# Cache copies, output weights and the first pair's weights are issued in another order in an eight-core mixer layer

## The chip, the cores and the metric

The program runs on all 8 cores of one Trainium2 chip, the same code on each. The metric is the device time of the slowest core in microseconds, as a median of several executions. A profile is taken of one execution, and its page is that of the slowest core, here core 3.

Engines: TensorE (PE; its weight loads are PEld), VectorE (DVE), ScalarE (ACT), GpSimd (POOL) and SyncE (SP). SP, ACT and POOL also issue DMA transfers, each in the order of its own program.

## What is computed

One decoder layer: an input projection, three dilated attention patterns for 12 heads, a convolution module, gates, an output projection and two norms. Beside the activations, it returns new caches. The part of the reference that the change moves most is the cache of the decoded samples, which is the old cache shifted by four rows:

```python
h = rms_norm(x, norm_pre)
z = jnp.einsum('btd,de->bte', h, w_in)
q, k, v, g_att, c_a, c_b, g_conv = jnp.split(z, SPLIT_POINTS, axis=-1)
att = attend(q, k, v).reshape(N, T, D_ATTN)      # three dilated windows, merged
u = c_a * jax.nn.sigmoid(c_b)
c = depthwise_causal_conv(jnp.concatenate([conv_prefix, u], axis=1), conv_dw_w, conv_dw_b)
c = jax.nn.silu(layer_norm(c, conv_ln_g, conv_ln_b))
c = jnp.einsum('btc,ce->bte', c, conv_pw_w) + conv_pw_b
mix = jnp.concatenate([att * jax.nn.silu(g_att), c * jax.nn.silu(g_conv)], axis=-1)
y = jnp.einsum('bte,ed->btd', mix, w_out)
out = x + rms_norm(y, norm_post)
...
kv_s.append(jnp.concatenate([buf, kvs], axis=1)[:, kvs.shape[1]:])
```

## The kernel before

Each core has half a prompt (1024 rows of its own, `xo`, and the 1024 rows before them, `xc`) and four sample sequences of four tokens. Products are in bf16 with sums in float32.

A planner written in Python makes one list of steps, `S`. Then every engine walks through this list and emits its own part of each step, with waits on semaphores. So the order of the list is the order on every engine and on every queue; a step that waits holds back what stands behind it on that engine alone.

The stages are these. *First stage*: 17 tiles of x are loaded by SP (line 1086), normalised and transposed, and a table `fill` puts projection products of the first head pair behind certain tiles (line 662); the rest of these products follows in a list (line 682). *Six head pairs*: the attention of pair p (scores, exponentials, values) is woven with the products of pair p + 1 (Q, KC, KO, VO, VC and so on) by `weave`. KO and VO products are evicted into a ring of three staging tiles `st`, stored to `kvo` from there by ACT (line 1416) and cast for the attention. KVS does the same for the samples' rows, stored to `kvs` (line 1412). VO and VC also go through a scratch in device memory (`bw`) and are read back in two other orders by SP (`v2`, `v3`, lines 1097 and 1101). *Last pair*: the attention is woven with the inputs of the convolution (`conv_in`, with `ccr`, four loads of cached rows by SP, line 1105). *Gates* (CG), *taps* of the convolution, *layer norm* and *pointwise* product, then the *output* product of 9 tiles by 4 banks. From the taps on, the samples' attention runs beside it; its cache tiles `kbs` and `vbs` are loaded by POOL (line 1733).

Each product is 16 matmuls of up to 512 columns (lines 1139 and 1142). Input weights are loaded by POOL with a cast, 30 units of two transfers (line 1712), into a ring of three slots; a unit is loaded into the next slot of the ring when the one there is done with. The first units are q, k, v and g of pair 0, in this order. The output weights come as two halves of four transfers each, one half ahead of the last pair and one ahead of the taps (line 1718); they take the place of the transposed x tiles.

The cache copies go from device memory to device memory on SP's queue, 64 transfers of up to 128 rows (line 1092). The planner appends 4 and 5 of them at two places of each pair, 4 after the last pair, and whatever is left after the last output tile:

```python
    def copy_some(k):
        for _ in range(k):
            if bg:
                add("copy", at=bg.pop(0), done=d_kvs.next())
```

## Time and profile before

| | us |
|---|---|
| median of 3 runs | 1534.37 |
| lowest and highest | 1533.0 and 1542.78 |
| span of the profiled execution, slowest core (3) | 1524.5 |
| span of its fastest core (7) | 1472.1 |
| TensorE busy in core 3's span | 1050.5 |
| VectorE, ScalarE busy | 458.3, 354.7 |

The span runs from the first to the last instruction of the core; the median holds the time around it as well. GB/s in the profile counts the bytes that a core's DMA engines landed: a copy between two places of device memory is read and written there, and a load with a cast to half the size is read at twice of what lands. The line on HBM gives reads and writes by the instructions' own account.

### The profile page before, as it was taken

What the parts mean: (1) busy time and instruction counts of PE and PEld (TensorE: products, weight loads), DVE (VectorE), ACT (ScalarE), POOL (GpSimd) and SP (SyncE); (2) the same over time, 40 slices, a digit from 0 to 9 for tenths busy, and PEclk for the clock granted to TensorE, in tenths of its full rate; (3) what the DMA queues carried; (4) which work ended last, traced back from release to release, by engine and by line L of the source; (5) the groups of instructions that cost most, each with busy time, mean ns of one, the idle gap of its engine ahead of it and who ended that gap; (6) DMA issues with size and microseconds to landing.
All of it is one profiled execution on the core that took longest, in us unless ns stands there. A gap on an engine that the chain in (4) does not pass through costs nothing.

```text
span 1524.5 us, 21690 instructions; the slowest of 8 cores (1472.1 to 1524.5 us)
## 1 busy us (share of the span) xinstructions
PE 1050.5 (69%) x8688; PEld 676.4 (44%) x8688; DVE 458.3 (30%) x619; ACT 354.7 (23%) x639; POOL 74.4 (5%) x143
## 2 busy tenths in 40 slices
PE   1789995795689659957978860997685279996000
PEld 1457574563456346736555630553353144442000
DVE  2551241333133214332224210345134523432000
ACT  3662331131123112221223110221123522221000
POOL 1000000000000000000000100001011011100000
PEclk9999998898889889988989985998799589998555
DMA  9663529597969695978697799573944277762999
GB/s 236 200 185 98 121 65 177 132 165 167 168 150 177 141 201 117 220 143 215 107 244 182 156 156 222 70 225 49 186 84 84 60 148 173 179 178 46 151 166 286
DMA packets 59749, 237.52 MB, mean 156 GB/s; under 512 B 5410, under 2 KB 31298, under 8 KB 52435
## 3 DMA queue, kind: packets, MB, share of 16 engines
q1 hardware_dynamic: 13859, 152.35, 40.4%
q0 software_dynamic: 19408, 62.40, 28.1%
q10 hardware_dynamic: 26384, 21.39, 4.5%
q8 instruction: 71, 1.16, 0.3%
q14 instruction: 27, 0.22, 0.1%
HBM read 270.82 MB, written 128.36 MB: 262 GB/s over the span
## 4 chain that ended last, share of the span: by engine, by line
PE 50%; DMA 21%; DVE 7%; ACT 5%; issue 4%; another core or an unknown queue 3%; ACTq 0%; DVEq 0%; SPq 0%; POOL 0%; POOLq 0%
PE bank L1142 18%; PE bank L1139 12%; PE bank L1332 8%; DMA kvs<-st 8%; DMA kvo<-st 6%; PE bank L1266 3%; DMA xt<-xo 2%; DMA kbs<-ckv 2%; PE bank L1187 2%; DMA vscr<-Vn 1%; DVE hb L1549 1%; DMA V<-vscr 1%; ACT junk L1393 1%; DVE ad L1599 1%
## 5 line engine op out<-in xcount | busy, mean ns | idle before, releaser
L1142 PE MATMUL bank<-hTo,wbf 128*128 128x512 bf16 (+1 forms) x1728 | 291.4, 319 | 48.5 <-ACT st L1364 47.7
L1139 PE MATMUL bank<-wbf,hTo 128*128 128x256 bf16 (+1 forms) x1728 | 206.1, 282 | 19.9 <-ACT kTn L1421 19.9
L1142 PEld LDWEIGHTS bank<-hTo,wbf 128*128 128x128 bf16 x1728 | 130.7, 99 | 183.1 <-issue 69.5
L1139 PEld LDWEIGHTS bank<-wbf,hTo 128*128 128x128 bf16 (+1 forms) x1728 | 170.7, 100 | 47.8 <-issue 21.1
L1139 PE MATMUL bank<-wbf,hTc 128*128 128x256 bf16 x768 | 94.7, 290 | 59.6 <-ACT st L1364 59.6
L1433 ACT ACTIVATE Pt<-bank 128x512 bf16<-128x512 f32 (+2 forms) x132 | 73.3, 559 | 226.8 <-DVE bank L1587 219.0
L1587 DVE SCALAR_TENSOR_TENSOR bank<-bank,Tt 128x512 f32<-128x512 f32 (+2 forms) x132 | 84.5, 647 | 115.7 <-PE bank L1166 69.8
L1139 PEld LDWEIGHTS bank<-wbf,hTc 128*128 128x128 bf16 x768 | 79.5, 104 | 74.3 <-issue 60.9
L1142 PE MATMUL bank<-hTc,wbf 128*128 128x512 bf16 x384 | 87.2, 381 | 0.0
L1599 DVE RECIPROCAL ad<-ad 128x256 f32<-128x256 f32 x48 | 83.0, 1738 | 0.0
L1364 ACT ACTIVATE st<-bank 128x512 f32<-128x512 f32 x48 | 28.7, 598 | 227.8 <-DMA kvs<-st 86.8
L1712 POOL DMA_DIRECT2D wbf<-win x60 | 31.9, 538 | 967.7 <-PE bank L1142 577.2
L1332 PE MATMUL bank<-hTc,mixT 128*128 128x512 bf16 (+1 forms) x288 | 72.4, 396 | 5.8 <-DVE mixT L1677 5.8
L1332 PE MATMUL bank<-hTo,mixT 128*128 128x512 bf16 (+1 forms) x288 | 69.5, 385 | 0.0
L1266 PE MATMUL bank<-upb,Dg 128*128 128x512 bf16 x248 | 62.2, 407 | 0.0
L1187 PE MATMUL bank<-Pt,onesb 128*128 128x128 bf16 (+1 forms) x360 | 55.7, 224 | 0.0
L1304 PE MATMUL bank<-qs_all,kts 128*128 128x4 bf16 x336 | 12.5, 165 | 62.5 <-DVE kts L1660 55.9
L1142 PEld LDWEIGHTS bank<-hTc,wbf 128*128 128x128 bf16 x384 | 37.1, 99 | 40.4 <-issue 0.7
L1684 DVE TENSOR_TENSOR yo<-bank,gpost 128x512 f32<-128x512 f32 (+1 forms) x36 | 24.8, 689 | 99.5 <-ACT junk_o L1478 92.8
L1499 DVE CAST Vn<-st 128x512 bf16<-128x512 f32 x24 | 10.3, 427 | 144.0 <-ACT st L1364 144.0
L1487 DVE SCALAR_TENSOR_TENSOR sg<-sg,bank 128x512 f32<-128x512 f32 x24 | 16.5, 688 | 115.1 <-ACT sg L1358 115.1
L1229 PE MATMUL bank<-identb,hb 128*128 128x128 bf16 (+1 forms) x272 | 22.3, 247 | 40.4 <-DVE hb L1549 40.4
(145 smaller groups left out, 1096.7 us busy)
## 6 DMA issues: line engine op xcount, KB each, us to landing
kvs<-ckv SPq DMA_DIRECT2D x60, 1536.0 KB, 34.0
wbf<-win POOLq DMA_DIRECT2D x60, 512.0 KB, 14.3
kvo<-st ACTq DMA_DIRECT2D x48, 256.0 KB, 3.7
kbs<-ckv POOLq DMA_DIRECT2D x28, 384.0 KB, 6.2
vbs<-ckv POOLq DMA_DIRECT2D x28, 384.0 KB, 8.6
xt<-xo SPq DMA_DIRECT2D x8, 1024.0 KB, 13.6
xt<-xc SPq DMA_DIRECT2D x8, 1024.0 KB, 7.1
xr<-xo SPq DMA_DIRECT2D x8, 1024.0 KB, 10.6
```

The source lines that it names most:

```text
L1139: ins = h.matmul(bk(s.b)[0:n, dst:dst + 256], src[:, k, t0:t0 + n], wbf[w.j][:, k, :], start=(k == 0), stop=(k == 15), skip_group_check=many)
L1142: ins = h.matmul(bk(s.b)[:, dst:dst + n], wbf[w.j][:, k, coff:coff + 128], src[:, k, t0:t0 + n], start=(k == 0), stop=(k == 15), skip_grou ...
L1187: ins_ = h.matmul(part(bk(b)), lhs, mov, start=(b not in begun), stop=True, skip_group_check=True)
L1229: ins = h.transpose(bkb(s.b + q)[:, kk * 128:kk * 128 + rows], hb[s.ti % 3][0:rows, 128 * k:128 * k + 128], identb[0:rows, 0:rows])
L1266: ins = h.matmul(bk(s.b), Dg[:, k, :], upb[s.cc][:, t0 + k:t0 + k + 512], start=(k == 0), stop=(k == 30))
L1332: ins = h.matmul(bk(s.b)[0:s.rows, :], mixT[:, c, t0:t0 + s.rows], wo[c // 8][:, c % 8, 512 * s.n4:512 * s.n4 + 512], start=(c == 0), stop ...
L1364: h.activation(st[s.i], bk(s.b), AF.Copy).then_inc(s.out[0], 1)
L1433: h.activation(Pt[s.pi][:, 0:n], bk(s.b)[:, 0:n], AF.Exp).then_inc(s.P[0], 1)
L1587: h.scalar_tensor_tensor(v, v, SCALE, t, ALU.mult, ALU.add).then_inc(s.bias[0], 1)
L1599: h.reciprocal(v, v).then_inc(s.out[0], 1)
L1684: h.tensor_tensor(yo[s.o.i][0:s.rows, 512 * s.n4:512 * s.n4 + 512], bk(s.b)[0:s.rows, :], gpost[0:s.rows, 512 * s.n4:512 * s.n4 + 512], AL ...
L1712: h.dma_start(out=wbf[s.j][:, 8 * q:8 * q + 8, :], in_=win_d[s.u, :, 2048 * q:2048 * q + 2048].rearrange("p (k c) -> p k c", k=8)).then_in ...
```

## The change

Four things change. A counter of matmul columns is kept over the products (`after_product`), and each time it passes a limit (15,000 from the fifth x tile on, 28,000 from the first pair on) one copy is appended, which waits on SP for the product before the present one. A copy is cut into pieces of 4096 bytes (`max_dma_last_dim`); up to now its pieces had 49,152. The output weights are eight steps of one transfer each, put between the steps of the last pair and of the samples' attention. The first pair's units come as k, v, q, g, the table `fill` is filled from the second tile on, and a weight slot is filled again when its own unit is done with, not in the order of a ring; `v2` and `v3` of the first pair both follow the write of its second quarter.

```diff
+    def after_product(cols, mark):
+        pace["marks"].append(mark)
+        if pace["every"]:
+            pace["cost"] += cols
+            if pace["cost"] >= pace["every"] and bg:
+                pace["cost"] -= pace["every"]
+                add("copy", at=bg.pop(0), done=d_kvs.next(), after=pace["marks"][-2:-1])
...
-        units += [("q", p, p), ("k", p, 6 + p), ("v", p, 12 + p), ("g", p, 18 + p)]
+        units += [("k", p, 6 + p), ("v", p, 12 + p), ("q", p, p), ("g", p, 18 + p)] if p == 0 else [("q", p, p), ("k", p, 6 + p), ("v", p, 12 + p), ("g", p, 18 + p)]
...
-            j, need = wring.next()
+            need = slot_free[j]
...
+        after_product(sum(16 * (n if coff is not None else 256) for (_, n, _, coff, _) in parts), s.pe)
...
-            if q == 0:
+            if q == (p == 0):
                 t = add("v3", p=p, vw=(d_vw.now(), d_vx.now()), after=V_free)
...
-    fill = {4: [Q(0, 0)], 5: [Q(1, 0)], 6: [KO(0, 0)], 7: [KO(0, 1)], 8: [Q(0, 1), Q(1, 1)], 9: [QS(0), KO(0, 2)], 10: [KO(0, 3)],
-            11: [KT(0), KT(1)], 12: [VO(0, 0)], 13: [KC(0, 0)], 14: [KC(1, 0)], 15: [VO(0, 1)], 16: [VO(0, 2)]}
+    fill = {1: [KO(0, 0)], 2: [VO(0, 0)], 3: [KO(0, 1), Q(0, 0)], 4: [VO(0, 1), Q(1, 0)], 5: [KO(0, 2), VO(0, 2)], 7: [KO(0, 3), VO(0, 3), Q(0, 1)],
+            8: [Q(1, 1), BW(0, 2)], 9: [QS(0), KT(0), BW(0, 3)], 10: [KT(1), VC(0, 0)], 11: [KVS(0)], 12: [VC(0, 1), KC(0, 0)], 13: [KC(1, 0), BW(0, 0)],
+            14: [VC(0, 2), KS(0)], 16: [KC(0, 1)]}
     for it in range(NT + 2):
+        if it == 4:
+            copy_rate(15000)
...
-    for f in [BW(0, 2), KC(0, 1), KC(1, 1), VO(0, 3), VC(0, 3), BW(0, 3), KVS(0, True), KS(0), VC(0, 2), VC(0, 1), BW(0, 1), VC(0, 0, True), BW(0, 0)]:
+    for f in [KC(1, 1, True), VC(0, 3, True), BW(0, 1)]:
...
+    copy_rate(28000)
     for p in range(6):
...
-            copy_some(4)
...
-            copy_some(5)
...
-            w = add("wo", half=0, after=(pe_proj.now(), v_hth.now()))
+            for q in range(4):
+                ci.insert(5 + 7 * q, wo_quarter(0, q, hTc_free))
...
+                after_product(16 * CH[ci][1], s.pe)
...
+            after_product(8192, s.pe)
...
-    w = add("wo", half=1, after=cg_end)
+    for q in range(4):
+        CS.insert(3 + 7 * q, wo_quarter(1, q, cg_end))
...
-    copy_some(len(bg))
+    assert not bg
...
+                e.wait_all(s.after)
+                h.dma_start(out=kvs_d[b, r0:r0 + nr, :], in_=ckv_d[b, 4 + r0:4 + r0 + nr, :],
+                            max_dma_last_dim=4096).then_inc(s.done[0], 16)
```

## Rows read from the trace of the kernel before

**Rows 1.** The page: span, TensorE's busy tenths in 40 slices, memory traffic.

```profile
span 1524.5 us, 21690 instructions; the slowest of 8 cores (1472.1 to 1524.5 us)
...
PE   1789995795689659957978860997685279996000
...
HBM read 270.82 MB, written 128.36 MB: 262 GB/s over the span
```

**Rows 2.** The chain of waits: shares by line; start us, us, what.

```profile
by line: PE bank L1142 18.4%; PE bank L1139 11.8%; PE bank L1332 8.4%; DMA kvs<-st 8.1%; DMA kvo<-st 6.1%; issue 4.5%; PE bank L1266 3.3%; another core or an unknown queue 3.2%; DMA xt<-xo 2.3%; DMA kbs<-ckv 2.1%; PE bank L1187 2.0%; DMA vs
...
243.07 30.84 DMA kvs<-st
...
338.04 26.11 DMA kvo<-st
...
488.64 23.96 DMA kvo<-st
...
547.10 25.44 DMA kvs<-st
...
901.22 48.85 another core or an unknown queue
...
1073.27 20.50 DMA kbs<-ckv
```

**Rows 3.** DMA issues: line, queue, count, KB each, median us to landing.

```profile
kvs<-ckv SPq DMA_DIRECT2D x60, 1536.0 KB, 34.0
...
kvo<-st ACTq DMA_DIRECT2D x48, 256.0 KB, 3.7
...
hTc<-wout POOLq DMA_DIRECT2D x4, 1024.0 KB, 50.3
...
convs<-cconv ACTq DMA_DIRECT2D x4, 52.0 KB, 2.6
```

**Rows 4.** Timeline of the issuing queue SP at the end.

```profile
1406.82 0.34 SPq L1123 DMA_DIRECT2D ys<-yo  x1
1407.21 13.81 SPq L1092 DMA_DIRECT2D kvs<-ckv  x15
```

**Rows 5.** Stretches of core 3: us, engines busy, clock, DMA share, GB/s.

```profile
0.00:45.00 45.00, 8.07 (x68) 7.01 (x68) 12.41 (x17) 16.51 (x20) 4.25 (x15) 1.00 0.95 240
...
45.00:154.00 109.00, 93.04 (x799) 67.79 (x800) 45.70 (x52) 52.48 (x76) 2.11 (x4) 0.97 0.55 154
...
442.00:589.00 147.00, 115.70 (x924) 80.16 (x923) 44.33 (x53) 31.97 (x58) 4.21 (x8) 0.88 0.82 166
...
1165.00:1240.00 75.00, 27.94 (x306) 17.29 (x303) 37.94 (x58) 32.38 (x46) 6.40 (x12) 0.63 0.42 84
...
1240.00:1406.00 166.00, 146.05 (x1032) 71.53 (x1030) 53.74 (x92) 36.94 (x95) 14.88 (x27) 0.96 0.61 143
...
1410.00:1450.00 40.00, 0.00 (x0) 0.00 (x0) 0.00 (x0) 0.00 (x0) 0.00 (x0) 0.50 1.01 165
...
1450.00:1490.00 40.00, 0.00 (x0) 0.00 (x0) 0.00 (x0) 0.00 (x0) 0.00 (x0) 0.50 0.95 159
...
1495.00:1524.00 29.00, 0.00 (x0) 0.00 (x0) 0.00 (x0) 0.00 (x0) 0.00 (x0) 0.50 0.92 298
```

**Rows 6.** Stretches of core 2, same columns.

```profile
1410.00:1450.00 40.00, 0.00 (x0) 0.00 (x0) 0.00 (x0) 0.00 (x0) 0.00 (x0) 0.50 1.05 172
1450.00:1490.00 40.00, 0.00 (x0) 0.00 (x0) 0.00 (x0) 0.00 (x0) 0.00 (x0) 0.50 0.94 157
```

**Rows 7.** Cores: span in us, mean granted clock.

```profile
core 2: 1493.2 us, clock 0.871
```

**Rows 8.** Timeline of TensorE around the start of attention.

```profile
124.48 7.07 PE L1142 MATMUL bank<-hTc,wbf 128*128 128x512 bf16 x32
...
154.35 3.62 PE L1142 MATMUL bank<-hTo,wbf 128*128 128x512 bf16 x16
```

**Rows 9.** Line 1733 from 1165 to 1406 us: count, duration, first and last.

```profile
L1733 POOL DMA_DIRECT2D kbs<-ckv x15: 527/533/577, 1167.9 to 1348.7; - x15
```

More of the change, by code:

```diff
@@ L294, in add, with copy_rate @@
         return s
+    bg = [(b, r0, min(128, 2044 - r0)) for b in range(4) for r0 in range(0, 2044, 128)]
+    pace = {"every": 0, "cost": 0, "marks": []}
+    def copy_rate(every):
+        pace["every"] = every
+    def after_product(cols, mark):
[5 more added lines that the diff above has]
+                add("copy", at=bg.pop(0), done=d_kvs.next(), after=pace["marks"][-2:-1])
     bank_free = [()] * 8
@@ L333, in load_unit @@
             U[name, p] = w
-    for _ in range(3):
-        load_unit()
+    for j in range(3):
+        load_unit(j)
     pj = Ring(2)
@@ L346, in project @@
         for w in last:
-            wring.freed[w.j] = (s.pe,)
+            slot_free[w.j] = (s.pe,)
+        after_product(sum(16 * (n if coff is not None else 256) for (_, n, _, coff, _) in parts), s.pe)
         return s
     def done_with(last):
-        for _ in last:
-            load_unit()
+        for w in last:
+            load_unit(w.j)
     tiles = [("o", 128 * i, 128) for i in range(8)] + [("s", 0, 16)] + [("c", 128 * i, 128) for i in range(8)]
@@ L546, in f @@
         def f():
-            s = add("bw", p=p, q=q, ready=(D[2 * p].vos[2 * q - 3] if q >= 2 else D[2 * p].vcs[2 * q]))
+            s = add("bw", p=p, q=q, ready=(D[2 * p].vos[2 * q - 3] if q >= 2 else D[2 * p].vcs[2 * q + (p == 0)]))
             s.done = (d_vx if q == 0 else d_vw).next()
@@ L651, in attention @@
         return out, later
-    bg = [(b, r0, min(128, 2044 - r0)) for b in range(4) for r0 in range(0, 2044, 128)]
-    def copy_some(k):
-        for _ in range(k):
-            if bg:
-                add("copy", at=bg.pop(0), done=d_kvs.next())
-    fill = {4: [Q(0, 0)], 5: [Q(1, 0)], 6: [KO(0, 0)], 7: [KO(0, 1)], 8: [Q(0, 1), Q(1, 1)], 9: [QS(0), KO(0, 2)], 10: [KO(0, 3)],
-            11: [KT(0), KT(1)], 12: [VO(0, 0)], 13: [KC(0, 0)], 14: [KC(1, 0)], 15: [VO(0, 1)], 16: [VO(0, 2)]}
+    fill = {1: [KO(0, 0)], 2: [VO(0, 0)], 3: [KO(0, 1), Q(0, 0)], 4: [VO(0, 1), Q(1, 0)], 5: [KO(0, 2), VO(0, 2)], 7: [KO(0, 3), VO(0, 3), Q(0, 1)],
+            8: [Q(1, 1), BW(0, 2)], 9: [QS(0), KT(0), BW(0, 3)], 10: [KT(1), VC(0, 0)], 11: [KVS(0)], 12: [VC(0, 1), KC(0, 0)], 13: [KC(1, 0), BW(0, 0)],
+            14: [VC(0, 2), KS(0)], 16: [KC(0, 1)]}
     for it in range(NT + 2):
+        if it == 4:
+            copy_rate(15000)
         if it < NT:
@@ L763, in conv_in, with wo_quarter, f @@
         return out
+    wo_done = [None, None]
+    def wo_quarter(half, q, after):
+        def f():
+            w = add("wo", half=half, q=q, after=after)
+            w.done = wo_done[half] = d_wo[half].next()
+        return f
     th_free = [(), (), ()]
@@ L779, in build @@
             weave(F, A)
-            copy_some(4)
             weave([KT(2 * n), KT(2 * n + 1), KVS(n, True), KS(n)] + V_steps(n), after_A)
             flush()
-            copy_some(5)
         else:
             C_free = (pe_kt.now(), pe_ks.now(), v_cast.now(), *(g.now() for g in d_st))
-            w = add("wo", half=0, after=(pe_proj.now(), v_hth.now()))
-            w.done = [d_wo[0].next() for _ in range(4)][-1]
-            wo_done = [w.done]
-            F += conv_in()
+            hTc_free = (pe_proj.now(), v_hth.now())
+            ci = conv_in()
+            for q in range(4):
+                ci.insert(5 + 7 * q, wo_quarter(0, q, hTc_free))
+            F += ci
             weave(F, A)
-            copy_some(4)
             later = after_A
@@ L1057, in build @@
         C[ci] = cload(*CT[ci])
-    w = add("wo", half=1, after=cg_end)
-    w.done = [d_wo[1].next() for _ in range(4)][-1]
-    wo_done.append(w.done)
     M = []
@@ L1715, in pool_program @@
                 e.wait_all(s.after)
-                for q in range(4):
-                    c0 = 8 * s.half + 2 * q
-                    h.dma_start(out=wo[s.half][:, 2 * q:2 * q + 2, :],
-                                in_=wout_d[128 * c0:128 * c0 + 256, :].rearrange("(c p) n -> p c n", p=128)).then_inc(s.done[0], 16)
+                q = s.q
+                c0 = 8 * s.half + 2 * q
+                h.dma_start(out=wo[s.half][:, 2 * q:2 * q + 2, :],
+                            in_=wout_d[128 * c0:128 * c0 + 256, :].rearrange("(c p) n -> p c n", p=128)).then_inc(s.done[0], 16)
             elif s.kind == "pw":
```

5 lines of the change are left out of this document (2 added, 3 removed).

## The prediction

> **What bounds the kernel now.** I read the page first: TensorE is idle in the last three of its 40 slices [rows 1], so the span ends without arithmetic. Next the chain of waits, because it says what the arithmetic before that tail waited for. Its shares by line name two groups: stores of 16 KB to `kvs` (8.1% of the span, 123 us) and stores of 256 KB to `kvo` (6.1%, 93 us), five long waits of the one and four of the other, two of each in [rows 2]. Then one wait of 48.85 us and one of 20.50 us on `kbs`. These are small transfers: the median `kvo` store lands in 3.7 us [rows 3], so what is waited for is not their own size.
>
> The timeline of the issuing queue says where the tail is from: the last `ys` store goes out at 1406.82 us and 15 cache copies follow it at once [rows 4]; they run alone to the end of the span, 1524.5 us. One copy is 1536 KB (1.573 MB), read from device memory and written to it, 64 in all, and the median one takes 34.0 us because four or five are issued together [rows 3].
>
> Last the table by stretches, for the resource behind all this. From 1410 to 1450 us nothing but copies runs: core 3 moves 165 GB/s, core 2 172 [rows 5, 6]. Each byte counts twice for the memory, so a core takes 330 and 344 GB/s of it; from 1450 to 1490 it is 318 and 314. Mean 326. After core 2 has ended (at 1493.2 us, [rows 7]) core 3 moves 298, 596 for the memory [rows 5]: its own engines could do more, so I take 326 for a core's part of a memory that cores share. The whole program reads 270.82 and writes 128.36 MB per core, 399.2 MB [rows 1]. At 326 GB/s that is 1224 us of the 1524.5. So the kernel has two clocks: TensorE's chain and the memory, and the change touches both.
>
> **The change part by part.** *Copies.* They leave the bursts and the tail and are issued one at a time, each behind a wait for the product before the one that triggers it. A full product is 16 x 512 = 8192 columns. At 15,000 columns a copy: some 20 full products from the fifth tile of the first stage give 10 copies. At 28,000: a head pair has 25 full products and two small ones, 205,824 columns, 7.35 copies (9 before); the last pair with the convolution's inputs 6.1; the gates 2.4; the taps 4.8; the output products take the last 4 within their first 13 of 36. The tail goes: end at 1410 (1406.8 and some 3 us for the `ys` store, as the small `convs` transfers land in 2.6; [rows 3, 4]) in place of 1524.5, 114 us.
>
> *4 KB descriptors.* The waits on stores last as long as the burst does: the `kvo` store that the chain names at 338.04 us waits 26.11 us, against 3.7. With one copy of 4 KB pieces in flight it shares with a copy that is over sooner. A copy in the crowd takes some 9.4 us (3.15 MB on both sides, at 335 GB/s); cut into 384 pieces over 16 engines that is 24 pieces of 0.39 us each. A 256 KB store is 16 pieces of 1 KB per engine; taking turns, it needs 16 x 0.39 = 6 us above its 3.7 us. The staging ring has three slots and a product lasts 3.5 us, some 10 us of cover, so a wait of 0 to 7 us is left at each of nine places: I take 3, 27 us of the 217. Bounds: 0 and 63.
>
> *Output weights in eight loads.* Four loads of 1024 KB stood in one row ahead of later loads on POOL's queue, median 50.3 us to landing [rows 3]. Spread between other work, the 20.50 us wait on `kbs` falls to about 5. The 48.85 us wait is for `ccr`, on SP's queue behind five copies; now one copy can stand ahead of it, 9.4 us, and PE has about two products of cover, 7 us: some 3 us, at four places, 12. Gain 15 + 37 = 52 us (bounds 30 and 65).
>
> *K and V first.* Six of the eight products that stood behind the first stage move into it. Attention starts at 154.35 us, the eight take the 28 to 30 us from 124.48 on [rows 8]. Of it 21 us would go if the stage had room; its TensorE is busy 93.0 of 109 us [rows 5], so at most 16. But x loads share SP's queue with copies: each copy issued ahead of one costs it up to 9.4 us. Eight copies precede the last x load. Price: 0 to 75 us; I take what the memory's sum below gives. With the products go eight `kvo` stores and four scratch writes on ACT's queue; their 3 MB are in that sum either way. The refill of slots by their own unit costs nothing: the first slot that frees is still q's, behind QS at the tenth tile.
>
> *What is queued behind the new waits.* SP's queue carries the x, T, `V2`, `V3`, `ccr` and `xr` loads and the y stores. A copy that waits for a product holds them all, but the product is one behind PE's present one, so the hold is a product or two (3.5 to 8 us) and all of these loads have more ahead of them except `ccr` and the x loads, counted above. POOL and ACT get no new waits.
>
> **The two sums.** *TensorE's side:* 1524.5 - 114 - (217 - 27) - 52 - 16 = 1152 us, if the memory gives all that is asked. *Memory's side:* from 1165 us on (layer norm, pointwise, output) the stage is paced by vector work and products, and takes 75 + 166 us. Core 3 moves 84 x 75 = 6.3 and 143 x 166 = 23.7 MB there [rows 5]; 15 `kbs` loads [rows 9] and as many of `vbs`, 384 KB each, are read at twice their landed size, 11.8 MB more; with four copies of 3.15 MB, 54 MB. The other 345 MB must pass before: 345 / 0.326 = 1058 us. 1058 + 241 + 4 (end of stores) = 1303 us. The larger sum decides. I check it by one pair: 442 to 589 us, core 3 moves 166 x 147 = 24.4 MB; with the second side of 9 copies (14.2) and of eight weight loads of 512 KB (4.2) 42.8 MB, 291 GB/s. With 7.35 copies (11.6 MB) it is 21.8 + 11.6 + 4.2 = 37.6 MB, 115 us at 326, while its TensorE side is 147 less its two store waits, 23.96 and 25.44 [rows 2], 98. So pairs become 115 us, bounded by memory, and the first stage (27.6 MB landed, 5.2 for weights' second side, 31.5 of copies, 64 MB) 197 us in place of 154. I add 15 us for the first 45 us, where the core is at 240 GB/s, and for stretches that don't fill it: 1318 us of span, and with the 9.9 us between span and median (1534.37 - 1524.5) **1328 us**.
>
> The weak number is 326. The Trainium skill, "HBM Reference", section "Specifications (TRN2)", gives each of two cores that share a memory about 358 GB/s when both stream. By it the sum would be 345 / 0.358 = 964, and 964 + 241 + 4 + 15 + 10 = 1234 us. The copy-only stretch here is below it, at 326.
>
> **Rivals.** *A. The memory gives more than 326.* For it: core 3 alone took 596, and small pieces may mix reads and writes better than 48 KB ones. Against: two cores together held 314 to 344 in 80 us. From 345 / (1152 - 241 - 4 - 15) = 387 GB/s on TensorE's side decides, 1152 + 10 = 1162 us; half way to it, at 356, it is 345 / 0.356 + 245 + 15 + 10 = 1239. Chance 0.15, 1160 to 1245 us. The skill's page above lies in this case.
>
> *B. The waits come back behind steady copies.* If x loads pay 75 us and stores, `V3`, T and `ccr` 15 us each time, the pairs are 130, not 115: 5 x 15 + 25 (first stage over 197) + 20 = 120 more, 1448. Also where the 4 KB limit doesn't take, since a store then takes turns with 48 KB pieces as now. For it: everything lands late as soon as copies are in flight, the `hTc` loads at 50.3 us too [rows 3]. Against: that was beside bursts of five. Chance 0.12, 1400 to 1490.
>
> *C. Slower: a 4 KB piece has a price of its own.* All copies share one ring per engine: 64 x 24 = 1536 pieces. From the first copy (about 50 us) to 1524 us there are 1474 us, so above 0.96 us a piece, 23 us a copy, the copies end later than now. At 1.1 us: 50 + 1690 = 1740. The trace has no such piece between two places of device memory; nearest are 52 KB `convs` rows that land in 2.6 us as a whole [rows 3], and 0.39 us is what the bandwidth allows. So the bounds are 0.22 (a copy at the 298 GB/s of core 3 alone, 5.3 us) and 0.39 us, far from 0.96, and I take 0.39. Chance 0.04.
>
> *D. No change within 1%:* memory saturated all along already, the copies only displace other work. It would need 399 MB / 1524 us = 262 GB/s to be the ceiling; 326 was seen. Chance 0.02.
>
> **Numbers.** Forecast 0.67, A 0.15, B 0.12, C 0.04, D 0.02. Own range of the forecast 1260 to 1390 (326 taken as 344 or 314, with 0 to 35 us of stalls). The 8-in-10 range leaves out the lower part of A, the upper part of B, C and D: 1235 to 1430 us. One per cent, 15 us, is about what a measurement of this kernel tells from no change: faster by over 1% 0.94 (forecast, A, B), within 1% 0.02, slower 0.04.
>
> **What would show it.** Right: last copy landed before 1230 us, end within 15 us of the last output product; no store wait over 10 us in the chain; pairs of 112 to 120 us with about 150 GB/s landed and the DMA share near full; attention starting at 175 to 205 us; first copies under 15 us each. Wrong: pairs near 100 us with copies landing in 5 to 7 us (A); long waits on x, T or `V3` in the chain (B); copies above 20 us with no backlog (C). The forecast falls if the memory's ceiling with small pieces is not the one that 48 KB pieces showed.

## The result

The changed kernel takes 1442.75 us (median of 4 runs, 1435.02 to 1478.68), the kernel before 1537.28 beside it: a ratio of 0.937, 95% interval 0.9325 to 0.9415. It is faster by 6%, where 1328 us, 13%, were forecast; the time lies above the stated range, where rival B had put it (1400 to 1490). In some executions the cores of one die show a lower granted clock than the others (in that of 1478.68 us 0.82 to 0.84 against 0.88 to 0.90): the medians and ranges here hold them, the ratios and their intervals leave them out, so two medians can differ where two ratios don't. The profiled execution took 1440.08 us, its slowest core, 0, 1438.2.

These lines of the page after answer to [rows 1]; in each row of digits a slice is 36 us.

```profile
span 1438.2 us, 21740 instructions; the slowest of 8 cores (1382.4 to 1438.2 us)
...
PE   1835437598997898799799889495856771489896
...
DMA  9886756976796789688878879796599992699961
...
HBM read 270.82 MB, written 128.36 MB: 278 GB/s over the span
```

The three idle slices at the end are gone. In their place TensorE is about half idle in slices 3 to 6 and in slice 8, in the first stage and at the start of the attention, and again between slices 26 and 31, in the last pair and the taps. (The idle slices 34 and 35 are layer norm and pointwise product, which were like this before.) The bytes are the same to the last digit, so the change only moved them.

SP's timeline at the end, which answers to [rows 4] (start us, us, engine, line, operation):

```profile
1324.59 0.77 SPq L1113 DMA_DIRECT2D kvs<-ckv  x1
...
1434.90 0.34 SPq L1145 DMA_DIRECT2D ys<-yo  x1
```

The last copy goes out 110 us before the last store and not behind it; the output's own products set the end.

The chain of waits after (start us, us, what), which answers to [rows 2]; the first line gives the shares by line from the page.

```profile
PE bank L1164 17%; PE bank L1161 17%; DMA kbs<-ckv 8%; PE bank L1354 6%; DMA kvo<-st 6%; DMA ccr<-cconv 5%; DMA xt<-xc 5%; DMA xt<-xo 3%; DMA vscr<-Vn 3%; PE bank L1209 2%; PE bank L1288 2%; DMA V<-vscr 2%; DMA y<-yo 2%; ACT junk L1415 1%; DVE ad L1621 1%
```

```profile
123.27 28.30 DMA xt<-xc
...
424.23 15.86 DMA kvo<-st
...
557.26 12.69 DMA kvo<-st
...
894.80 31.48 DMA ccr<-cconv
...
969.09 19.45 DMA ccr<-cconv
...
1000.66 15.47 DMA ccr<-cconv
...
1096.37 25.12 DMA kbs<-ckv
...
1139.89 28.91 DMA kbs<-ckv
```

The long waits on `kvs` stores are gone, and the `kvo` waits are shorter: 9.9 to 15.9 us in place of 19 to 26. But `ccr` takes 66 us in three waits where it took 48.85 in one, `kbs` is 8% of the chain where it was 2.1%, and loads of x are 8% where `xt<-xo` was 2.3%. The chain counts a transfer from its issue to its landing. TensorE itself stood idle for `ccr` 40.8 us in three waits, before 49.2 in one, and for `kbs` 51.6 us, before 28.3.

DMA issues (line, queue, count, KB each, median us to landing), against [rows 3]:

```profile
kvs<-ckv SPq DMA_DIRECT2D x60, 1536.0 KB, 16.8
...
kvo<-st ACTq DMA_DIRECT2D x48, 256.0 KB, 7.6
kbs<-ckv POOLq DMA_DIRECT2D x28, 384.0 KB, 11.6
...
xt<-xc SPq DMA_DIRECT2D x8, 1024.0 KB, 21.4
...
hTc<-wout POOLq DMA_DIRECT2D x4, 1024.0 KB, 30.7
```

Two lines of the kernel before, which [rows 3] leave out:

```profile
kbs<-ckv POOLq DMA_DIRECT2D x28, 384.0 KB, 6.2
...
xt<-xc SPq DMA_DIRECT2D x8, 1024.0 KB, 7.1
```

Copies land sooner than before, and so do the first half of the output weights, the input weights (13.1 us against 14.3) and T (6.6 against 9.0). But what the chain names lands later: a `kvo` store in 7.6 us against 3.7, `kbs` in 11.6 against 6.2, `xt<-xc` in 21.4 against 7.1. Before, bursts disturbed what ran at the time; now a copy is in flight in 72% of the time between 380 and 870 us, and two or three at once in 35%.

Three stretches of core 0, with the columns of [rows 5]:

```profile
45.00:154.00 109.00, 55.44 (x438) 40.01 (x436) 23.78 (x29) 29.72 (x43) 1.07 (x2) 0.74 0.77 168
154.00:243.00 89.00, 43.66 (x318) 30.17 (x319) 24.90 (x26) 25.19 (x36) 0.00 (x0) 0.70 0.58 134
...
754.00:874.00 120.00, 108.95 (x924) 77.30 (x923) 44.21 (x53) 31.73 (x58) 4.22 (x8) 0.97 0.85 177
```

In the first stage TensorE is busy 99 us of 198 at a granted clock of 0.70 to 0.74, where it was 93 of 109 at 0.97. A pair takes 120 us here with 109 of them busy.

The span by stages, from the timelines of the slowest core of each run (the mark of the first stage, and of "attention starts" below, is VectorE's first step on a score, in these runs 3 us behind the first score product, and before the change 6.4 us behind the product at 154.35 from which the prediction counted). e3 is the changed kernel without its copies, f6 with half of them, and f3 one of the two best, all below.

| us | before | after | e3 | f6 | f3 |
|---|---|---|---|---|---|
| first stage, to VectorE's first score | 161 | 252 | 192 | 221 | 160 |
| five pairs | 710 | 627 | 583 | 581 | 636 |
| last pair, gates, taps | 291 | 302 | 227 | 259 | 307 |
| layer norm, pointwise | 77 | 78 | 73 | 76 | 82 |
| output products | 162 | 170 | 162 | 163 | 194 |
| after the last product | 124 | 9 | 9 | 9 | 9 |
| span | 1525 | 1438 | 1246 | 1309 | 1388 |

So 115 us of tail and 83 us of the pairs went, and 91 us of first stage, 11 of last pair, gates and taps and 9 of all behind them came.

### The profile page after: what moved, and what is told of

It is laid out like the page before. It is cut to its first block, busy times and chain, and to the rows that moved or that the text cites. A ratio compares the mean times of both kernels' runs of the same rounds, so it can differ in the third digit from the quotient of the medians.

```text
span 1438.2 us, 21740 instructions; the slowest of 8 cores (1382.4 to 1438.2 us)
## 1 busy us (share of the span) xinstructions
PE 1063.3 (74%) x8688; PEld 685.5 (48%) x8688; DVE 458.4 (32%) x619; ACT 353.5 (25%) x639; POOL 74.7 (5%) x143
## 4 chain that ended last, share of the span: by engine, by line
PE 50%; DMA 32%; DVE 6%; issue 5%; ACT 5%; SPq 1%; ACTq 0%; POOL 0%; DVEq 0%; POOLq 0%
PE bank L1164 17%; PE bank L1161 17%; DMA kbs<-ckv 8%; PE bank L1354 6%; DMA kvo<-st 6%; DMA ccr<-cconv 5%; DMA xt<-xc 5%; DMA xt<-xo 3%; DMA vscr<-Vn 3%; PE bank L1209 2%; PE bank L1288 2%; DMA V<-vscr 2%; DMA y<-yo 2%; ACT junk L1415 1%; DVE ad L1621 1%
## 5 line engine op out<-in xcount | busy, mean ns | idle before, releaser
L1164 PE MATMUL bank<-hTo,wbf 128*128 128x512 bf16 (+1 forms) x1728 | 288.4, 317 | 12.4 <-ACT st L1386 12.2
L1161 PE MATMUL bank<-wbf,hTo 128*128 128x256 bf16 (+1 forms) x1728 | 213.5, 288 | 46.6 <-DVE hTo L1578 27.7
L1161 PEld LDWEIGHTS bank<-wbf,hTo 128*128 128x128 bf16 (+1 forms) x1728 | 174.8, 102 | 78.5 <-issue 48.1
L1316 PE MATMUL bank<-identb,kbs 128*128 128x128 bf16 x336 | 27.5, 241 | 51.6 <-DMA kbs<-ckv 51.6
L1251 PEld LDWEIGHTS bank<-identb,hb 128*128 128x128 bf16 (+1 forms) x272 | 19.6, 113 | 73.7 <-issue 73.2
## 6 DMA issues: line engine op xcount, KB each, us to landing
kvs<-ckv SPq DMA_DIRECT2D x60, 1536.0 KB, 16.8
wbf<-win POOLq DMA_DIRECT2D x60, 512.0 KB, 13.1
kbs<-ckv POOLq DMA_DIRECT2D x28, 384.0 KB, 11.6
xt<-xc SPq DMA_DIRECT2D x8, 1024.0 KB, 21.4
```

Of the source, the lines that this page charges most:

```text
L1161: ins = h.matmul(bk(s.b)[0:n, dst:dst + 256], src[:, k, t0:t0 + n], wbf[w.j][:, k, :], start=(k == 0), stop=(k == 15), skip_group_check=many)
L1164: ins = h.matmul(bk(s.b)[:, dst:dst + n], wbf[w.j][:, k, coff:coff + 128], src[:, k, t0:t0 + n], start=(k == 0), stop=(k == 15), skip_grou ...
L1251: ins = h.transpose(bkb(s.b + q)[:, kk * 128:kk * 128 + rows], hb[s.ti % 3][0:rows, 128 * k:128 * k + 128], identb[0:rows, 0:rows])
L1316: ins = h.transpose(bkb(4 + q)[:, 128 * hh:128 * hh + 128], kbs[s.c.i][:, 128 * hd:128 * hd + 128], identb)
```

## The experiments

The theory at the start: copies that are always in flight make each load and store late, the x loads above all, which they hold on SP's queue. The rival: the copies are cheap, and TensorE's side of the sum was too small from the start. A second rival is that 4 KB pieces cost something of their own. Ratios are to the kernel before, run beside each. e1 to e8 ran on one chip, e9 to e12, f5 and f6 on a second, f1 to f4 on a third. The changed kernel itself has 0.937 (the result), 0.927 (e9) and 0.929 (f1), and it did not run beside e1 to e8, so a difference of about 1% between headings shows nothing; the stages, read in each run's own trace, say more.

### What the copies cost, and in which form

**e3_no_copies** drops the copies from the changed kernel.

```diff
-                add("copy", at=bg.pop(0), done=d_kvs.next(), after=pace["marks"][-2:-1])
+                bg.pop(0)
```

> The changed kernel without any cache copy; it leaves out the rows of the sample cache that are copied from the old one. It measures what the copies cost in all: TensorE's side of the prediction's sum said 1152 us of span if memory gives all that is asked. Theory H+M (copies cost 280 us in waits and bandwidth): 1110 to 1170. Rival (the order of products and weights in the changed kernel has a bound of its own, such as the first stage's new table): above 1220.

Measured: 1247.51 us, 0.8099 (0.8011 to 0.8187). Two stretches of core 7:

```profile
45.00:174.00 129.00, 90.83 (x708) 64.90 (x706) 47.17 (x52) 52.07 (x74) 1.06 (x2) 0.81 0.36 111
192.00:310.00 118.00, 108.82 (x923) 77.67 (x922) 45.09 (x55) 31.81 (x58) 4.26 (x8) 0.97 0.40 95
```

Both are true. The copies cost 192 us of the span of 1438. And without any, the kernel takes 1246 us, not the 1152 of the forecast's TensorE side: a pair takes 115 to 118 us with 108 to 111 of them busy at almost the full clock, and the DMA share is 0.35 to 0.40, so memory doesn't hold it. The first stage takes 192 us with no copy in it, 31 more than before.

**e4_before_4k** is the other end: the kernel before, with 4 KB pieces and nothing else.

```diff
-                h.dma_start(out=kvs_d[b, r0:r0 + nr, :], in_=ckv_d[b, 4 + r0:4 + r0 + nr, :]).then_inc(s.done[0], 16)
+                h.dma_start(out=kvs_d[b, r0:r0 + nr, :], in_=ckv_d[b, 4 + r0:4 + r0 + nr, :], max_dma_last_dim=4096).then_inc(s.done[0], 16)
```

> The kernel before the change with copies in pieces of 4 KB and nothing else. If pieces taking turns is what the stores wait for, the 217 us of store waits fall to about 90, partly given back to memory: 1440 to 1490, the tail of 118 us as it was. If a store waits for the bandwidth of the burst whatever the pieces: 1520 to 1545. If a 4 KB piece has a price of its own: the tail of 15 copies grows above 125 us.

Measured: 1563.85 us, 1.0163 (1.0063 to 1.0262): slower by 1.6%, above both ranges. SP's timeline at the end (core 3), and then the copy-only stretches of core 2, where [rows 6] had 172 and 157 GB/s:

```profile
1424.23 106.82 SPq L1092 DMA_DIRECT2D kvs<-ckv  x15
```

```profile
1430.00:1470.00 40.00, 0.00 (x0) 0.00 (x0) 0.00 (x0) 0.00 (x0) 0.00 (x0) 0.50 0.97 162
1470.00:1510.00 40.00, 0.00 (x0) 0.00 (x0) 0.00 (x0) 0.00 (x0) 0.00 (x0) 0.50 0.98 168
```

The copy-only rate is the same with 4 KB pieces: over all eight cores these two stretches have 152 to 168 GB/s landed, 304 to 336 of memory, where 1410 to 1450 us had 157 to 172 before. The tail of 15 copies did grow, from 117 to 138 us on core 3, which is the sign that was named for a price of the piece. But core 2 began its tail 31 us ahead of core 3 before, and 10 us ahead here, and a core is faster while the other one doesn't copy [rows 5]. From the first issue of the two to the last landing (counted from the start of each core's span) it is 148 us in both kernels, and 148 to 150 for the three other pairs of neighbouring cores. So the ceiling of 326 holds, and a small piece has no price in bandwidth (rival C falls). But in bursts of four and five they don't shorten waits either: the chain holds nine `kvo` waits of 19 to 23 us, the median `kvo` store lands in 10.5 us, and the issue itself takes time. Two pieces of the same chain:

```profile
873.96 10.70 SPq L1092
884.71 18.31 SPq L1092
```

SP stood 29 us in the issue of copies, and the `ccr` load that was queued behind them was the next long wait (42.33 us).

**e1_no_first** keeps copies out of the first stage and paces them a little closer afterwards.

```diff
-            copy_rate(15000)
+            copy_rate(0)
-    copy_rate(28000)
+    copy_rate(25000)
```

> The changed kernel with no cache copy in the first stage; from the first pair on a copy every 25,000 columns in place of 28,000, so that all 64 still go out. Theory H (copies on SP's queue hold and delay the x loads, which stretches the first stage to 243 us of products and 281 us to the start of attention): attention starts at 135 to 165 us, the pairs grow from 119 to 124 us, the total falls by 50 to 100 us to 1340 to 1390. Rival M (device memory is the bound everywhere, the same bytes must pass): the pairs grow by what the first stage saves, total 1425 to 1450.

Measured: 1427.96 us, 0.9255 (0.9145 to 0.9365). Attention starts at 191 us and not at 252, as without any copy; but five pairs take 650 us and not 627, and the output 193 and not 170. Most of the 61 us was given back: a copy moved is not a copy saved.

**e2_48k** puts the pieces of the changed kernel back to 48 KB.

```diff
-                h.dma_start(out=kvs_d[b, r0:r0 + nr, :], in_=ckv_d[b, 4 + r0:4 + r0 + nr, :],
-                            max_dma_last_dim=4096).then_inc(s.done[0], 16)
+                h.dma_start(out=kvs_d[b, r0:r0 + nr, :], in_=ckv_d[b, 4 + r0:4 + r0 + nr, :]).then_inc(s.done[0], 16)
```

> The changed kernel with copies in pieces of 48 KB as before the change. If the 4 KB pieces are what shortened the store waits (a 256 KB store has 16 pieces per engine and takes turns with the copy's pieces): store waits of 9 to 16 us grow to 15 to 25, kvo landing from 7.6 us to 12 or more, total 1470 to 1530. If spreading the copies did it alone: total within 15 us of 1443 and the same store landing times.

Measured: 1412.37 us, 0.9208 (0.9081 to 0.9335): not slower than with 4 KB. The median `kvo` store lands in 8.2 us against 7.6, a copy in 13.7 against 16.8. The step "4 KB pieces cut the store waits" is in doubt; f1 to f4 take it up.

### The first stage

The theory now: the first stage pays twice, for the order of its products and for x loads held behind copies.

**e5_old_first** is e1 with the first stage of the kernel before (units, table, list), so the two differ in that order alone.

```diff
...
-    fill = {1: [KO(0, 0)], 2: [VO(0, 0)], 3: [KO(0, 1), Q(0, 0)], ...
+    fill = {4: [Q(0, 0)], 5: [Q(1, 0)], 6: [KO(0, 0)], 7: [KO(0, 1)], ...
...
-    for f in [KC(1, 1, True), VC(0, 3, True), BW(0, 1)]:
+    for f in [BW(0, 2), KC(0, 1), KC(1, 1), VO(0, 3), VC(0, 3), BW(0, 3), ...
```

> The kernel e1_no_first (no copies in the first stage, 25,000 columns after it) with the first stage of before: units q, k, v, g, the old table fill and the old list behind it. One change against e1. Theory L (the new table puts products right behind the tile that they read, so they wait for that tile's transposes and evictions and run at the lower clock; without any copy attention starts at 192 us, before the change at 161): attention starts at 155 to 165 us in place of 191, total 1390 to 1410 against 1428. Rival M (memory sets the total, 31 us saved early come back in the pairs): 1418 to 1438.

Measured: 1397.59 us, 0.906 (0.9001 to 0.9119). Attention starts at 159 us. The stretch from 45 us on, of e5 (core 7) nearly to the start of attention, and then of e1 (core 6) to its last transposes:

```profile
45.00:154.00 109.00, 93.44 (x810) 68.39 (x811) 45.78 (x52) 52.12 (x77) 3.00 (x6) 0.97 0.53 153
```

```profile
45.00:173.00 128.00, 89.83 (x700) 64.23 (x698) 47.15 (x52) 51.31 (x72) 1.06 (x2) 0.81 0.39 112
```

With K and V first and no copy about, e1 does 700 matmuls in 128 us, and 18 us of products still follow; e5 has done 810 in 109. The reason stands in TensorE's timeline of e1 (in brackets the idle time before the row, and what ended it):

```profile
127.97 6.11 PE L1161 MATMUL bank<-wbf,hTc 128*128 128x256 bf16 x32 [5.67 <-DVE hTc L1578]
```

and in the stretch of this product:

```profile
128.00:134.00 6.00, 6.00 (x34) 4.44 (x35) 0.85 (x1) 1.02 (x1) 0.00 (x0) 0.58 1.02 273
```

The new table puts a product right behind the tile it reads, so TensorE waits for that tile's transposes to be copied out, and then runs its 32 matmuls in 6.11 us where one of this size at the full clock takes 3.5 (the 7.07 us at 124.48 in [rows 8] are two). After the wait the granted clock is 0.58 here, near the lower of its two levels (1.2 of 2.4 GHz); over this stage it is 0.81, and 0.97 in e5.

**e6_lag_fill** keeps K and V first, but fills each tile's products some two tiles later.

```diff
-    fill = {1: [KO(0, 0)], 2: [VO(0, 0)], 3: [KO(0, 1), Q(0, 0)], 4: [VO(0, 1), Q(1, 0)], 5: ...
+    fill = {3: [KO(0, 0)], 4: [VO(0, 0)], 5: [KO(0, 1), Q(0, 0)], 6: [VO(0, 1), Q(1, 0)], 7: ...
...
-    for f in [KC(1, 1, True), VC(0, 3, True), BW(0, 1)]:
+    for f in [KC(0, 1), KC(1, 1, True), VC(0, 3, True), BW(0, 1)]:
```

> The changed kernel with the same products of the first stage two tiles later in the table, so that each reads tiles that were transposed two steps before; copies as changed. Theory L: last transposes at 200 to 215 us in place of 234, total 1410 to 1425. Rival H (in the changed kernel the x loads behind copies set that stage, not the products): last transposes at 228 to 240, total 1435 to 1450.

Measured: 1405.63 us, 0.9107 (0.9049 to 0.9166). The last transposes are done at 203 us and not at 234, and attention starts at 225 and not at 252: 27 us for a lag of two tiles, with copies as they were.

**e7_act_copies** issues the first stage's copies from ScalarE's queue, so that x loads stand behind none of them.

```diff
-                add("copy", at=bg.pop(0), done=d_kvs.next(), after=pace["marks"][-2:-1])
+                add("copy", at=bg.pop(0), done=d_kvs.next(), after=pace["marks"][-2:-1], act=pace["every"] == 15000)
...
-            elif s.kind == "copy":
+            elif s.kind == "copy" and not s.act:
...
+            elif s.kind == "copy" and s.act:
...
```

> The changed kernel with the copies of the first stage issued from ScalarE's queue in place of SP's, with the same waits. Theory H (on SP's queue a copy's wait for a product holds the x loads behind it, and they stand behind the copy's pieces too): last transposes at 180 to 205 us in place of 234, total 1400 to 1425. Rival M (x loads and copies share the bandwidth whatever the queue): 225 to 240 and 1430 to 1455.

Measured: 1412.66 us, 0.9151 (0.9101 to 0.9201). Attention starts at 208 us, 44 sooner than in the changed kernel, so 44 of the 60 us that copies cost there (252 against e3's 192) go with the place on SP's queue. How the hold works is read in the chain of the changed kernel (after, core 0):

```profile
165.12 5.74 PE bank L1161 x32
...
170.93 0.52 SPq L1113
...
171.54 16.09 DMA xt<-xc
...
193.51 5.22 PE bank L1161 x32
...
198.79 0.52 SPq L1113
...
200.05 20.61 DMA xt<-xc
```

It is a ring. The copy waits for a product; the x load waits behind the copy; the next products wait for that x load's tile; and the next copy waits for those. At 15,000 columns, some two products, the turn shown takes 28 us, of which the load's 16 to 21 us would otherwise be prefetched. Before, all x loads were issued by 97 us; here the last goes out at 200, in e7 at 144. An x load right behind a copy pays twice: it is issued late, and it takes 16 to 28 us to land, 1 to 5 us after the copy ahead of it, where x loads from the ninth on took 6 to 12 before. In e7 no x load stands behind a copy, yet those that run beside one still take 11 to 28 us; how the 44 us divide between late issue and slow landing is not shown. In e7 `vscr`, late scratch writes on ACT's queue, is 7.0% of the chain (2.9% in the changed kernel), so a part of its gain seems to be lost there.

**e8_ccr_ahead** issues each `ccr` load six products ahead of its use.

```diff
-            out += [cb(cc, 0), cb(cc, 1), ...
+            out += [ccr_load(cc), cb(cc, 0), cb(cc, 1), ...
...
```

> The changed kernel with each of the four ccr loads issued six products ahead of its use on the same queue. Theory W (ccr is issued where PE needs it since SP's queue no longer runs ahead, and then stands behind a copy: waits of 31.5, 19.5 and 15.5 us in the chain): these waits fall under 20 us together, total 1395 to 1425. Rival M (the copies then catch up later): 1430 to 1450 with the time back in the taps.

Measured: 1410.67 us, 0.9101 (0.9019 to 0.9184). The wait of TensorE on `ccr` fell from 40.8 us to 25.5, and the last pair takes 108 us and not 131; gates and taps take back 5 of these 23 us. The wait did not fall under the 20 us expected: the loads of 60 KB take this long to land (last line, us min/median/max):

```profile
DMA to landing us min/median/max: 11.2/21.8/32.2
```

### Repeats, combinations and the output weights

**e9_changed_again** is the changed kernel as it stands, beside the next three.

> The changed kernel itself, on the chip of the next three, so that they are compared with it there: ratio to before 0.930 to 0.945, first stage and pairs as in its first profile.

Measured: 1423.26 us, 0.9269 (0.9202 to 0.9335), a little below the range.

**e10_old_first_48k** is e5 with 48 KB pieces (the diffs of e5 and e2 together).

> The kernel e5_old_first (old first stage, copies from the first pair on at 25,000 columns) with pieces of 48 KB in place of 4 KB: the one change again, at another place. Theory P (small pieces cost: they take turns with weights, stores and cache tiles one for one, and a copy then needs more turns): 10 to 30 us less than e5, ratio 0.887 to 0.900. Rival (the gain in e2 was another chip): 0.902 to 0.910, as e5.

Measured: 1422.08 us, 0.9256 (0.919 to 0.9323). The `kvo` waits of ScalarE sum to 82.3 us, the longest 20.2: with the old first stage, 48 KB pieces seem to lose what it gains, against both expectations. e5 ran on another chip; f1 to f4 repeat this on one.

**e11_together** has the old first stage, copies from the fifteenth tile on, 48 KB pieces and the early `ccr` loads (the diffs of e5, e2 and e8, and this one).

```diff
-        if it == 4:
+        if it == 14:
-    copy_rate(28000)
+    copy_rate(26000)
```

> Old first stage with copies from its fifteenth tile on only, when its x loads are out, 48 KB pieces, ccr loads six products ahead, and 26,000 columns a copy later; the spread copies and the eight weight loads as changed. If the parts found so far add: attention starts at 160 to 170, total 1345 to 1375, ratio 0.870 to 0.890. If memory takes back what is saved: 1385 to 1400.

Measured: 1411.82 us, 0.9186 (0.9121 to 0.9252): above both ranges and not better than e5. Its attention starts at 195 us, 59 behind the last transposes (40 in e5; the first score product is at 178), and its `kvo` waits sum to 102.3.

**e12_wo_rows** puts the output weights back into two rows of four loads.

```diff
-            for q in range(4):
-                ci.insert(5 + 7 * q, wo_quarter(0, q, hTc_free))
+            for q in range(4):
+                wo_quarter(0, q, hTc_free)()
...
+    for q in range(4):
+        wo_quarter(1, q, cg_end)()
...
-    for q in range(4):
-        CS.insert(3 + 7 * q, wo_quarter(1, q, cg_end))
```

> The changed kernel with the output weights in two rows of four loads at their old places. Theory: loads behind a row wait (49 and 20 us before the change), total 15 to 40 us above e9, ratio 0.945 to 0.965. Rival (the row was late only because of the bursts beside it, and nothing needs what stands behind): within 8 us of e9.

Measured: 1429.91 us, 0.9295 (0.9209 to 0.9382). Against e9 (same chip) nothing that can be told apart: beside paced copies eight loads in place of two rows show no gain. Differences of less than about 1% can't be seen here.

### Piece size and first stage, two by two on one chip

> The changed kernel, as reference for the next three on one chip: ratio to before 0.925 to 0.940.

> The changed kernel with pieces of 48 KB. Theory P1 (4 KB pieces cost, as in e2): ratio at least 0.01 below f1. Theory P2 (they gain, as between e5 and e10): at least 0.01 above f1. Theory P0 (chips differ, the piece size hardly matters once copies go one by one): within 0.007 of f1.

> Old first stage without copies in it, 25,000 columns a copy after it, 4 KB pieces: ratio 0.900 to 0.915 if e5 holds, and then 0.015 to 0.03 below f1.

> The same as f3 with pieces of 48 KB. P1: at least 0.01 below f3. P2 (more copies per pair than in the changed kernel, so stores and cache tiles more often meet a copy): 0.01 to 0.025 above f3. P0: within 0.007 of f3.

f1 is the changed kernel, f2 is e2 again, f3 is e5 again and f4 is e10 again, with their diffs. So the second line of the table differs from the first in three things: the order of the first stage, no copies in it, and 25,000 columns a copy behind it.

| | 4 KB pieces | 48 KB pieces |
|---|---|---|
| changed first stage | f1 1435.39, 0.9289 (0.9179 to 0.9399) | f2 1420.42, 0.9282 (0.9224 to 0.9339) |
| old first stage, no copies in it | f3 1393.89, 0.9097 (0.9037 to 0.9158) | f4 1418.37, 0.9273 (0.9218 to 0.9329) |

In the changed kernel the size of the pieces shows no effect. With the old first stage, 4 KB gain some 1.8%; of the 25 us between the two spans, 23 lie in the five pairs (636 us in f3, 659 in f4). The table of waits, of f3 (core 7) and then of f4 (core 1): engine, what it waited for, us in total, times, longest.

```profile
ACT st L1385 <- DMA kvo<-st: 70.7, 9, 13.2
PE bank L1315 <- DMA kbs<-ckv: 54.8, 10, 13.3
```

```profile
PE bank L1314 <- DMA kbs<-ckv: 87.8, 11, 19.0
ACT st L1384 <- DMA kvo<-st: 87.7, 8, 20.7
```

The longest waits are shorter by 6 to 7.5 us. The `kvo` waits lie ahead of the last pair, and with 4 KB they are 17 us shorter in sum, although the median store lands later (10.8 us against 7.2). The `kbs` waits lie behind the pairs, where the two kernels differ by less than 5 us. Why the size of the pieces matters at f3's pace (one copy per 25,000 columns) and not at f1's is not shown.

### Half the copies, and the best version

**f6_half_copies** issues every second copy and leaves the others out.

```diff
-                add("copy", at=bg.pop(0), done=d_kvs.next(), after=pace["marks"][-2:-1])
+                at = bg.pop(0)
+                if len(bg) % 2:
+                    add("copy", at=at, done=d_kvs.next(), after=pace["marks"][-2:-1])
```

> The changed kernel with every second copy left out; the rows of 32 of the 64 copies are not written. With none it takes 1247 us, with all 64 about 1435. Theory W (each copy costs in waits, holds and turns, about 2.9 us): 1325 to 1355. Theory M (a ceiling: nothing is lost until memory is full): 1250 to 1300.

Measured: 1310.52 us, 0.8462 (0.8416 to 0.8507). None costs 0.810, half 0.846, all 0.929 (f1): the first 32 copies take 0.036 of some 1540 us, 1.7 us each, the second 32 0.083, 4.0 us each. By stages (the table above) it is sharper: five pairs take 581 us with half the copies and 583 with none, 627 with all. Half are free in the pairs; what they cost is in the first stage (29 us for five copies) and in the last pair, gates and taps (32). The total lies between the two theories. In f6 a copy is in flight in 37% of the time between 380 and 870 us and never two at once, and the median `kvo` store lands in 3.0 us.

**f5_old_first_ccr** is f3 with the early `ccr` loads (the diffs of e5 and e8).

> The kernel f3 (old first stage, no copies in it, 25,000 columns, 4 KB pieces) with each ccr load six products ahead. If the parts add: ratio 0.885 to 0.900, 15 to 25 us below f3's 0.910, with ccr waits under 25 us in place of 48. If memory takes the time back: 0.905 to 0.915.

Measured: 1396.0 us, 0.9024 (0.8973 to 0.9075), between the two ranges and the lowest ratio of the kernels that write every row. f3 (and e5, the same kernel) stands at 0.9097 and 0.906; the intervals overlap and f3's time was 1393.89, so a gain by the early `ccr` loads is not shown. By stages the last pair takes 117 us against f3's 140, and the stages before and behind it give all of it back (spans of 1393 and 1388 us). Both are better than the kernel before and than the changed one (f1 on f3's chip, e9 on f5's).

## Why the prediction was wrong

The sign was right, and so was the place of the largest gain; the size was off by 120 us of span (1438.2 against 1318). By stages, with the forecast's own terms (197 us of first stage counted from the later mark is 203; 245 us behind the taps leave 1073 for all before), the miss is 49 us in the first stage (252 against 203), 52 in the pairs (627 against 5 x 115), 7 in last pair, gates and taps (302 against 295) and 12 behind the taps (257 against 245). The step that failed is the one that takes the time of a stage from the larger of two sums, each as if the other cost nothing: in the first stage because copies and loads wait for each other, in the pairs because the two sums are level.

**The tail: right.** 114 us were forecast, 115 went. The end is 9 us behind the last output product, within the 15 named. The last copy landed at 1357.8, though, not before 1230: the copies came at the forecast places in the program (ten in the first stage, 37 in the pairs, four beside the output products), but these places came later. Nor did the first copies take under 15 us (16.4, 15.6 and 21.3).

**K and V first: wrong in sign.** "At most 16" us of gain, with the memory's sum as the price. The order costs 31 us by itself: e3 has 192 us without a copy against 161, and e1 against e5 shows the same 32 with nothing changed behind the first stage. The step took the eight products' room from busy time alone (93.0 of 109 us) and did not ask which tile each product reads. Behind its own tile a product waits 4 to 6 us for the transposes (e1) and then runs at a granted clock of 0.58. With a lag of two tiles 27 us come back (e6).

**The hold on SP: wrong.** "The hold is a product or two (3.5 to 8 us)" saw a queue, not a ring. Two products do lie between copies, but those products need the x load that stands behind the copy, so each turn costs a whole load (28 us, chain above). Copies cost the first stage 60 us, 44 of them by their place on SP's queue, ahead of the x loads (e7). And the memory was not the bound there: from 45 to 243 us 30.2 MB landed, with the second side of ten copies (15.7) and of the weights (5.2) 51.1 MB in 198 us, 258 GB/s. So the step "197 us, by the memory's sum" failed: that sum is a lower bound, and in this stage the memory ran at four fifths of the ceiling that it assumes.

**The pairs: "the larger sum decides" failed.** TensorE's side of a pair was put at 147 - 49 = 98 us. But [rows 5] showed 115.70 us of the 147 busy; a wait taken from the chain cannot bring a pair below its busy row, except as far as that row shrinks with a better clock (0.88 to 0.97, 115.70 to 108.82). Without copies a pair takes 117 us. Over the whole kernel, 1152 against e3's 1246 is 47 us of first stage, 63 of pairs (583 against 710 less the 190 of store waits) and 16 less elsewhere. The mis-sized 98 did not enter the forecast, as memory's 115 was the larger, but it hid what mattered: the two sides are level, 117 and 115. With half the copies memory's side is (37.6 - 11.6) / 0.326 = 80 us, and there the larger side does decide (581 us, 116 a pair). With all of them a pair takes 125. The memory then runs at 304 GB/s (177 x 120 us, with the second side of seven copies and eight weight loads, 36.4 MB), 93% of the ceiling. That neither side can then wait for the other without loss is argued, not shown: f6 has fewer bytes and also never two copies at once, so it is not separated whether the pairs lose their time to the memory's rate or to single stores that land too late for a ring of three tiles (median 7.6 us against 3.0 in f6).

**The ceiling of 326: right.** e4 gives 304 to 336 with pieces of the other size. The Trainium skill, "HBM Reference", section "Specifications (TRN2)", has some 358 GB/s for each of two cores that stream together; no copy-only stretch here reached it while the neighbouring core copied too (157 to 172 GB/s landed on the eight cores, 314 to 344 of memory); core 6, whose neighbour ended at 1472 us, landed 247 GB/s from 1450 to 1490 us. So rival A, which lay there, falls.

**4 KB pieces: right per piece, wrong in what it bought.** Around the wait at 424.23 us the DMA records of the trace show pieces of 1 KB, of stores, and pieces of 4 KB, of copies, side by side: 425 and 580 start from 430 to 440 us, and in the 2 us from 434 on 99 and 99. A store of 256 pieces needs 6 us at the first rate; 6 were forecast. In the kernel before, in the wait at 338.04 us, it is 65 of stores and 55 large pieces of copies (344 to 358 us), beside weight loads. But the waits on stores in the chain went from 217 us to 79 (5.5%, all of it `kvo`) and not to 27. In the wait of 15.86 us two stores stood on ACT's queue together, the first piece started 4 us after the issue, and two copies were in flight, not one, since in the pairs a copy takes 17 us and the next comes after 17.5 (medians). That 48 KB do as well (f2) fits the same turns: a single copy of 48 KB pieces has two per engine, so after two turns it is over. That it was the burst of five that made large pieces bad, and that pacing had ended this already, is argued from the counts; the equal times are shown, and with the old first stage they are not equal (f3, f4). The Trainium skill, "DMA: Bandwidth & Descriptors", section "Queues, rings and completion order", says that an engine goes round between the queues it has work for, a packet of several descriptors at a time. That both queues are served side by side agrees with the trace (425 to 580 pieces in 10 us); how many pieces one turn holds no count here shows.

**Output weights and `ccr`: wrong.** 52 us were booked. e12 shows no effect of the eight loads. `ccr` was to hold TensorE 3 us at four places and held it 40.8 us at three (before 49.2 at one): loads of 60 KB took 11.6 to 31.5 us to land. "One copy can stand ahead of it" took only SP's queue into account; in e8 the loads are issued six products sooner and still take 21.8 us (median), among copies and output weights that are in flight at that time. `kbs` was to lose 15 us and rose from 2.1% of the chain (32 us) to 8% (115), TensorE's idle time for it from 28.3 us to 51.6: copies that ran alone in the tail now run beside these loads, whose median landing went from 6.2 us before to 11.6 (7.3 without copies, e3).

**The chances.** Rival B had the mechanism and the places, with a chance of 0.12: waits behind steady copies, on x loads (75 us; the copies cost that stage 60) and in the pairs (130 us; 125), with 20 us elsewhere (19). That its total, 1448, comes within 6 us is in part luck: its first stage was 24 us too short, as it had no price for the order of the products, and its five pairs were 23 us too long. What spoke against it, that late landings belong to bursts of five, was taken for an answer without a price for one copy that is always there.

**What stays open.** Why 4 KB help only with the old first stage and its pace; whether the early `ccr` loads gain anything there; how the 44 us on SP's queue divide between late issue and slow landing; and which share of a pair's extra 9 us is which wait.

## What to carry to other kernels

Background traffic on an in-order queue must not wait for work that needs a load queued behind it: a wait that looks one product long becomes a ring, and each turn costs a load. Two bounds that lie within a few per cent of each other may not hide each other; look at the busy row of the stage, not at the span less its waits, before calling one of them the smaller (here half of the copies were free in the pairs, and all of them cost 44 us). And a product moved forward to fill a gap should stay behind the data it reads (two tiles were enough for 27 us here), or it turns the gap into a wait at a lower clock.

## What was not expected of the hardware

Issuing can block. Fifteen copies in 48 KB pieces leave SP in 13.81 us [rows 4]; in 4 KB pieces, one behind the other, they take 106.82 us (e4), most of the 138 us until the last has landed, and single issues in mid-kernel took 10.70 and 18.31 us. Everything else on that queue stands still meanwhile. One by one (after) an issue takes 0.5 us (median).

A piece of 4 KB between two places of device memory costs no bandwidth against 48 KB: 152 to 168 GB/s landed per core over the eight cores (e4) against 157 to 172 before, and 148 us in both for the 30 copies of cores 2 and 3 together.
